# Another order of all steps, and two more places for input rows, in a decoder layer kernel

## The edit

The rank of the first tile's preparation goes from -4 to -10; steps at or below -9.5 come before all others that are ready, in order of rank. Rows 768 to 1023 (half of the second tile) get two places of their own, `xq0` and `xq1`, in place of turns in the two buffers `xt0` and `xt1`. The planner counts 6 us in place of 3 us for the landing of an x row load behind the first tile, and slightly shorter matmuls and transposes. `HOW` has other values, so the order of all steps is another one.

```diff
-HOW = (5.0, 0, (5000001, 5000181))
+HOW = (14.0, 3, (44800006, 44800117, 44800189, 44800276, 44800329, 44800347, 44800351, 44800357))
...
-        def load(key, out, in_, mb, rank, reads=(), sem=None, eng="sp", writes=()):
-            N.add(eng, dma_fn(out, in_), reads=reads, writes=[key] + list(writes), us=0.78 if eng == "pool" else 0.4, rank=rank, sem=sem or key, mb=mb, lag=3.0)
+        def load(key, out, in_, mb, rank, reads=(), sem=None, eng="sp", writes=(), lag=3.0):
+            N.add(eng, dma_fn(out, in_), reads=reads, writes=[key] + list(writes), us=0.78 if eng == "pool" else 0.4, rank=rank, sem=sem or key, mb=mb, lag=lag)
...
-            N.add("pe", fn, reads=reads, writes=[tok], us=0.222 * len(pairs) * (hi - lo) / 512, rank=rank, soft=soft)
+            N.add("pe", fn, reads=reads, writes=[tok], us=0.2165 * len(pairs) * (hi - lo) / 512, rank=rank, soft=soft)
...
+        xq = [at(f"xq{i}", [P, D], F32, MG + (8 + 4 * i) * K1) for i in range(2)]
+        for i in range(2):
+            reg(f"xq{i}", MG + (8 + 4 * i) * K1, 4 * K1)
+
         def norm_sub(row, s, rank):
             if row < 512:
                 t, k = xt0[s], f"xs{s}"
+            elif 512 <= row < 1024 and s > 1:
+                t, k = xq[s - 2], f"xq{s - 2}"
             else:
                 i = n_x[0] % 2
                 n_x[0] += 1
                 t, k = xt[i], f"xt{i}"
-            load(k, t[:], xin[row:row + P, :], 0.5, -19.55 + 0.3 * s if row < 512 else rank - 0.5, reads=["wx.1"] if rank in (-0.45, -0.42) else [])
+            load(k, t[:], xin[row:row + P, :], 0.5, -19.55 + 0.3 * s if row < 512 else rank - 0.5, lag=3.0 if row < 512 else 6.0, reads=["wx.1"] if rank in (-0.45, -0.42) else [])
...
-                N.add("pe", tr, reads=[f"xn{s}" for s in range(nsub)] + ["ident"], writes=[tok], us=0.11 * nsub, rank=rank, soft=[keys[c]])
+                N.add("pe", tr, reads=[f"xn{s}" for s in range(nsub)] + ["ident"], writes=[tok], us=0.1 * nsub, rank=rank, soft=[keys[c]])
...
-            make_hT(T * TT, 4, lambda c: hTp[T][:, c, :], hp(T), T - 0.9 if T > 1 else -0.6 if T else -4)
+            make_hT(T * TT, 4, lambda c: hTp[T][:, c, :], hp(T), T - 0.9 if T > 1 else -0.6 if T else -10.0)
```

## What the kernel has to compute

```python
mod = silu(c) @ w_ada + b_ada                 # six vectors: sh1, sc1, gt1, sh2, sc2, gt2
h = rmsnorm(x, norm_mix_g) * (1 + sc1) + sh1
x_rnn, y_rnn, u_pool, g_a, g_b = split(h @ w_in)
xr = causal_conv(x_rnn, conv_w, conv_b)       # width 4, by channel
hr = rg_lru(xr, ...)                          # h_t = a_t h_{t-1} + sqrt(1 - a_t^2) i_t x_t, gates block diagonal
A = (gelu(y_rnn) * hr) @ w_branch_a
B = (pool_scale * (block_diag(trailing_means(u_pool) - u_pool, w_pool) + b_pool)) @ w_branch_b
x = x + gt1 * ((sigmoid(g_a) * A + sigmoid(g_b) * B) @ w_out)
h = rmsnorm(x, norm_mlp_g) * (1 + sc2) + sh2
x = x + gt2 * (square(relu(h @ w_up)) @ w_down)
return rmsnorm(x, final_g)
```

## Baseline

| what | value |
|---|---|
| time, median of 3 runs | 1188.84 us |
| profiled execution | 1189.46 us, span of its slowest core 1187.9 us |
| busy share of the span | TensorE 90%, VectorE 60%, ScalarE 58%, GpSimd 21% |

### One profiled run, no edit

One profiled execution on the slowest core, in us unless ns is written; L12 is line 12 of the kernel. 1 busy time (PEld: TensorE's weight loads), 2 busy tenths in 40 slices (PEclk: granted clock), 3 DMA queues, 4 the chain that ended last, 5 costly groups with the idle time before them and its releaser, 6 DMA issues.

```text
span 1187.9 us, 16767 instructions; the slowest of 8 cores (1180.7 to 1187.9 us)
## 1 busy us (share of the span) xinstructions
PE 1063.4 (90%) x5262; PEld 492.6 (41%) x5262; DVE 716.0 (60%) x1060; ACT 685.5 (58%) x1054; POOL 244.6 (21%) x307
## 2 busy tenths in 40 slices
PE   0256687999999899899799999999999999999996
PEld 0123343444444344344344444444444444444442
DVE  4457877953666968977787686136403556070446
ACT  2267888575969788547888037930364211626354
POOL 2403343210413243222221013100000000022145
PEclk9888798999999999999999999999999999999998
DMA  9999775853265484416226512704030321001013
GB/s 272 229 195 203 181 193 159 232 162 119 39 161 125 71 214 88 117 27 148 45 73 199 209 72 48 131 1 72 1 71 14 58 41 31 1 18 54 18 71 124
DMA packets 46230, 127.34 MB, mean 107 GB/s; under 512 B 3888, under 2 KB 11456, under 8 KB 43840
## 3 DMA queue, kind: packets, MB, share of 16 engines
q1 hardware_dynamic: 21920, 90.82, 22.7%
q0 software_dynamic: 24224, 35.46, 20.7%
HBM read 144.93 MB, written 29.37 MB: 147 GB/s over the span
## 4 chain that ended last, share of the span: by engine, by line
PE 77%; DMA 7%; issue 5%; DVE 4%; ACT 3%; SPq 2%; POOL 1%; POOLq 0%; DVEq 0%; ACTq 0%
PE ps L579 75%; DMA w_bb<-w_b 4%; DMA ada<-w_adaT 2%; SPq L547 2%; DMA xt<-xin 1%; DVE xr L561 1%; PE ps L659 1%; ACT a L553 1%; ACT poolB L553 1%; DVE a L561 1%; POOL stat L568 1%; PE ps L912 0%; ACT L553 0%; DVE xrb L561 0%; PE ps L1094 0%
## 5 line engine op out<-in xcount | busy, mean ns | idle before, releaser
L561 DVE TENSOR_TENSOR ps<-ps,gtb 128x512 f32<-128x512 f32 x160 | 111.8, 699 | 253.1 <-PE ps L579 253.0
L579 PE MATMUL ps<-h2T,wup 128*128 128x512 bf16 x1024 | 223.5, 379 | 0.2 <-ACT h2T L553 0.2
L579 PE MATMUL ps<-wdn,ff 128*128 128x512 bf16 x1024 | 222.6, 379 | 0.0
L553 ACT ACTIVATE ps<-ps 128x512 f32<-128x512 f32 x128 | 74.0, 584 | 183.4 <-PE ps L579 183.0
L561 DVE SCALAR_TENSOR_TENSOR xr<-ps,vecs,xr 128x510 f32<-128x510 f32 (+2 forms) x192 | 135.7, 742 | 57.6 <-ACT xr L553 54.3
L579 PEld LDWEIGHTS ps<-wdn,ff 128*128 128x128 bf16 x1024 | 100.1, 98 | 120.9 <-issue 0.3
L579 PEld LDWEIGHTS ps<-h2T,wup 128*128 128x128 bf16 x1024 | 99.9, 98 | 119.8 <-issue 0.3
L561 DVE TENSOR_TENSOR x<-ps,x 128x512 f32<-128x512 f32 x160 | 110.3, 691 | 15.8 <-DVE ps L561 1.2
L568 POOL TENSOR_TENSOR thi<-thi,a 128x1024 f32<-128x1024 f32 x32 | 79.2, 2481 | 172.0 <-ACT a L553 101.1
L561 DVE TENSOR_TENSOR_SCAN a<-thr,hst,thi 128x512 f32<-128x512 f32 x64 | 85.9, 1377 | 17.3 <-POOL thi L568 17.2
L568 POOL TENSOR_SCALAR stat<-stat 128x1 f32<-128x1 f32 x65 | 18.0, 277 | 348.4 <-ACT xn L553 196.8
(11 more groups left out here) (125 smaller groups left out, 1435.5 us busy)
## 6 DMA issues: line engine op xcount, KB each, us to landing
wTb<-w_adaT SPq DMA_DIRECT2D x32, 512.0 KB, 5.2
xt<-xin SPq DMA_DIRECT2D x29, 512.0 KB, 6.9
ada<-w_adaT SPq DMA_DIRECT2D x16, 512.0 KB, 18.2
x<-xin SPq DMA_DIRECT2D x16, 512.0 KB, 10.5
yout<-x SPq DMA_DIRECT2D x16, 512.0 KB, 2.6
wdn<-w_dn POOLq DMA_DIRECT2D x6, 1024.0 KB, 13.9
wup<-w_up POOLq DMA_DIRECT2D x6, 1024.0 KB, 14.3
q_h<-hTm SPq DMA_DIRECT2D x4, 1024.0 KB, 5.6
```

The lines of the kernel that those rows point to most:

```text
L553: N.add("act", lambda e: e.activation(out=out() if callable(out) else out, in_=in_() if callable(in_) else in_, func=func, **kw), reads=re ...
L561: return m(**args)
L579: ins = e.matmul(ps[tok.bank][:, lo:hi], lhsT=l, rhs=r, start=(first and i == 0), stop=(last and i == n - 1))
```

## Expected

The prediction took TensorE to set the time, with the change's worth decided in the first 240 us. Gains of 3 + 4 + 8 = 15 us gave 1174 us, in a range of 1156 to 1192 us.

## Timing with the edit

New time over old: 0.9914, so faster.

The kernel after takes 1178.11 us (median of 4 runs), the kernel before 1188.29 us (median of 4). The ratio is 0.9914, with a 95% interval of 0.9896 to 0.9931, so 10.2 us are gone. The profiled execution took 1178.28 us; its slowest core, core 0, has a span of 1176.6 us against 1187.9 us of core 1 in the kernel before. All ratios, and the medians of the experiments, leave out runs in which one die stood at a lower clock than the other; among the four runs of the kernel before there is one such run (1207.44 us), and without it the median is 1187.74 us and the gain 9.6 us.

What follows compares the result with a forecast made beforehand.

Steps and rivals of the forecast that it cites:

- the three early terms: Gains at three TensorE waits in the first 240 us: first evictions 3 us, new places 4 us, merged weight 8 us.
- the worth of the change is decided in the first 240 us and then shifts a dense rest: TensorE idles and clocks lower before 240 us, then is busy nearly without a gap, so early gains carry through.
- 3 us from putting the first evictions first: First product, at 54.3 us: four first-tile evictions on ScalarE could be through at 51.1 us, giving about 3 us.
- 4 us from the new places, out of a 5.8 us wait put down to ScalarE's squaring of rows: Half of the second tile no longer queues for two buffers, cutting TensorE's 5.8 us wait by 4 us.
- 8 us out of the 13.4 us behind the merged weight: After 100 us: fewer rows through shared buffers and earlier issue return about 8 us of TensorE's wait for merged-weight evictions.
- a better clock early and longer waits late cancel: Fewer gaps may lift the 0.84 to 0.88 clock (40 to 200 us); longer dense-part waits offset it, net zero.
- The way to the other side, 1202 us, by weights that land later: Earlier x rows share DMA engines, weights land later, merged-weight waits double: about 1202 us; slower by over 2% got 0.07.

## Afterwards

### Why the time was near the forecast and the reason was not

**The main cause.** The gain arises at one wait behind 560 us, where tile 6 passes into tile 7 and which the new order has all but taken away. In the kernel before TensorE stood 8.21 us from 585 us on for a cast by VectorE, because the `w_x` products of tile 7, on which VectorE's next convolution and that cast depend, were issued behind products of tile 6 that the cast does not need, and because VectorE ran two scans (2.45 us) ahead of the cast. In the kernel after 24 of those products come behind the `w_x` products, 32 in all cover VectorE's work, the cast comes ahead of the scans, and the wait is 0.35 us. Both kernels have issued the same products at this place, and on the median core they reach it at the same time, 579.1 us before and 578.9 us after. From there the kernel after gains 7.9 us in the wait and 1.7 us behind it, where TensorE of the kernel before runs its first products at a lower clock (two products in 1.06 us in place of 0.59 us). That is 9.6 us of the 9.9 us by which the median core's span is shorter.

The experiments agree as to the place. A kernel with the old order up to the steps that the planner places at 480 us and the new order behind took 0.9947 (0.9929 to 0.9965) of the time before, and the wait is gone in it; the reverse took 1.0015 (0.9993 to 1.0037), and the wait of 8.21 us is there; the whole change takes 0.9914 (0.9896 to 0.9931).

**The time itself.** The forecast was 1174 us, in a range of 1156 to 1192 us; measured were 1178.11 us. A gain of 15 us was forecast and 10.2 us came. The size was near by luck: the three early terms make up the 15 us, but of the early lead only 0.4 us were left at 560 us, and the gain came from a place that the forecast had set to zero.

**That the worth of the change is decided in the first 240 us and then shifts a dense rest.** This step failed. The rest was not dense: of the 200 us from 400 to 600 us TensorE was busy for 184.83 us in the kernel before, and it waited 10.1 us for casts between 480 and 640 us. A lead that TensorE brings goes into such waits. With the new order up to the steps planned at 480 us and the old one behind, TensorE was 8.8 us of work ahead at 400 us, 1.2 us at 500 us and 0.2 us at 800 us.

**3 us from putting the first evictions first.** Right where it acts and nothing at the end. The first product starts 3.8 us earlier, at 50.5 us. With the two early parts in the otherwise old order it started at 50.0 us, and the kernel took 1.0003 (0.9987 to 1.002) of the time before.

**4 us from the new places, out of a 5.8 us wait put down to ScalarE's squaring of rows.** The term was read from the wrong releaser. On core 0 of the kernel before the same wait is put down to the load of `wpl` (one factor of the merged weight), 5.8 us, and in the kernel after TensorE waits 6.6 us for that load, up to 82.23 us. With the two early parts in the otherwise old order TensorE waited 9.7 us for it, so the places did not shorten the wait.

**8 us out of the 13.4 us behind the merged weight.** That wait did fall, to 2.4 us, and at 150 us the kernel after is 10.8 us of work ahead. At 240 us it is 3.9 us ahead. ScalarE held an eviction behind the squaring of an x row that took 12.89 us to come, and TensorE stood 3.80 us behind it; the rest of the loss is only in part traced to waits. What an early gain is worth depends on the order behind it. In the old order the places and the first evictions gave nothing. In the new order with the places taken away the trace shows 3.4 us less lead at 800 us; the two times, 1181.13 and 1185.93 us, are too few to settle it.

**That a better clock early and longer waits late cancel.** This was the second failed step, since the decisive term was set to zero. The clock between 40 and 200 us did not rise (0.84, 0.86, 0.87 and 0.83 by stretches of 40 us, against 0.88, 0.84, 0.85 and 0.88). The new order lengthened one later wait for a cast, to 3.96 us at 454 us, and took away the longest, 8.21 us; TensorE's waits for casts behind 260 us fell from 12.0 to 7.0 us.

**The way to the other side, 1202 us, by weights that land later.** It did not come. The load of `wpl` held TensorE 0.8 us longer than on core 0 before, and the waits for the merged weight shrank.

**What stays open.** The splice with the new order behind 480 us and the whole change were timed on different occasions, and the intervals of their ratios just touch. By those ratios the order ahead of 480 us adds about 4 us; by the lead at 800 us (8.9 and 9.8 us) it adds about 1 us. So the later order alone is shown to make about half of the gain, and by the traces nearly all of it. The stall was not taken out of the old order by itself: the splice changes all steps behind its cut and also assigns the PSUM banks anew, for which there is no run of its own.

### What to carry to other kernels

A lead early in a program is worth something only if no later wait absorbs it: before summing early gains, list every wait of the bounding engine up to the end, and follow a measure of work done (here the weight loads) along the whole run. When an engine with independent work stalls for another one, look at what it issued just before; work that the other engine waits for belongs ahead of work that it does not need, and the latter is to be kept as a filler for the wait. A reordered schedule is tested by splicing the two orders at a cut, in both directions, with the cut moved off any load that only one order has prepared.

### What the runs showed that was not expected

- Two orders can meet in a wait that neither has alone: cut at a planned 420 us, the old prefix and the new rest met the load of the weight `w_ga` issued 10 us later than in the kernel after, TensorE waited 7.1 us for it (1.2 us in the kernel after), and the kernel took 1192.19 us, 1.005 (1.003 to 1.007) of the time before.
- The stall does not depend on what lies ahead of it: with the new order up to a planned 420 or 480 us and the old one behind, TensorE's wait for the same cast is again 8.2 us, though TensorE of the median core comes to it 4.3 and 0.9 us earlier than in the kernel before.
